# Low halves of the second block's weights made on VectorE instead of GpSimd

## The diff under test

The lane stays VectorE throughout the second block. GpSimd keeps its own work there (`gla_ke`, `gdn_am`) and loses its calls of `lows`; VectorE gets them at the same places of the woven order. `dve_rms_norm` now calls `lows` for the first unit before its reciprocal, and the row work of the delta net is split so that the first units' halves come after its first part.

```diff
@@ pe_block2
-        self.lane = "GP"
...
-        self.lane = "VE"
...
+    def dve_token_major(self, e, st):
+        for k in range(KD):
+            if k % 2 == 0:
+                self.lows(e, self.VE, st, "unit", k)
+            yield
+        yield
...
@@ dve_block2
-        self.dve_rms_norm(e, "rms2", t, U, "mix_norm_g_2", "um2", low=lambda k: self.split_low2(e, k))
-        drain(self.dve_gdn_rows(e))
-        fill = itertools.chain(iter(range(8 + 8 + 9)), self.dve_gdn_inputs(e, range(8), [t(70), t(71), t(70)]))
+        self.dve_rms_norm(e, "rms2", t, U, "mix_norm_g_2", "um2", first="blk2", low=lambda k: self.split_low2(e, k))
+        rows = self.dve_gdn_rows(e)
+        next(rows)
+        self.first_lows(e, VE, "blk2")
+        pump(self.dve_token_major(e, "gv"), rows, 1)
+        drain(rows)
+        drain(self.dve_follow(e, "gr2", range(12, 16)))
+
+        def att_inputs():
+            yield from self.dve_follow(e, "aq", range(16, 20), fine=True)
+            yield from self.dve_follow(e, "ak", range(20, 24), fine=True)
+            yield from self.dve_token_major(e, "av")
+        fill = itertools.chain(att_inputs(), self.dve_gdn_inputs(e, range(8), [t(70), t(71), t(70)]))
...
@@ dve_gdn_inputs
         for k in tiles:
+            self.lows(e, VE, "gd", k)
             yield
...
@@ dve_merge
-                yield
-                yield
+                self.lows(e, VE, "mg", br, f)
+                yield
+                yield
+                self.lows(e, VE, "mb", br, f)
...
@@ pool_block2 (pool_follow, pool_token_major, pool_gdn_inputs and pool_merge are gone)
-        self.lows(e, self.GP, "blk2", "first", 0)
-        self.first_lows(e, self.GP, "blk2")
-        drain(self.pool_token_major(e, "gv"))
-        drain(self.pool_follow(e, "gr2", range(12, 16)))
...
-        fill = itertools.chain(att_inputs(), self.pool_gdn_inputs(e, range(8)))
-        pump(self.pool_gla(e), fill, 0.85)
-        drain(fill)
+        drain(self.pool_gla(e))
         self.pool_meet(e, "met1")
-        fill = self.pool_gdn_inputs(e, range(8, 16))
-        pump(iter(range(ATT_HEADS * BLK)), fill, 0.8)
-        drain(fill)
         self.pool_meet(e, "met2")
-        fill = self.pool_merge(e, [0, 1])
-        pump(self.pool_gdn(e), fill, 1.0)
-        drain(fill)
+        drain(self.pool_gdn(e))
         self.pool_meet(e, "met3")
-        drain(self.pool_merge(e, [2]))
```

## What the kernel has to compute

```python
x = first_block(x, c, ...)      # two SwiGLU parts, RG-LRU and convolution mixer
x = second_block(x, ...)        # hybrid_layer per layer, then rmsnorm
return third_block(x, ...)      # gMLP and Mamba-2 mixer, MLP

# second block, in short
u = rmsnorm(x, mix_norm_g)
proj = u @ w_in                 # inputs of the three mixers and the gates of the merge
y = sum_i sigmoid(gate_i) * (mixer_i(proj) @ w_branch_i)
x = x + y @ w_out
x = x + swiglu(rmsnorm(x, ffn_norm_g))
```

## The kernel as it stood

| | before |
|---|---|
| time, median of 3 runs | 4193.23 us (4191.51 to 4198.72) |
| profiled execution, its own time | 4191.44 us |
| its span | 4189.6 us |
| mean granted TensorE clock | 0.929 |
| PE busy | 3663.3 us (87%) |
| DVE busy | 2116.6 us (51%) |
| ACT busy | 1456.5 us (35%) |
| POOL busy | 292.9 us (7%) |
| chain that ended last | PE 66%, DVE 22%, ACT 8% |
| low halves on DVE | 452, 547.5 us busy, mean 1211 ns |
| low halves on POOL | 76, 189.0 us busy, mean 2487 ns |

### Profiler output for the unedited kernel

One profiled execution on the slowest core, in us unless ns is written; L12 is line 12 of the kernel. 1 busy time (PEld: TensorE's weight loads), 2 busy tenths in 40 slices (PEclk: granted clock), 3 DMA queues, 4 the chain that ended last, 5 costly groups with the idle time before them and its releaser, 6 DMA issues.

```text
span 4189.6 us, 40054 instructions
## 1 busy us (share of the span) xinstructions
PE 3663.3 (87%) x15604; PEld 2828.9 (68%) x15604; DVE 2116.6 (51%) x2801; ACT 1456.5 (35%) x1815; POOL 292.9 (7%) x152
## 2 busy tenths in 40 slices
PE   7999778898999886557998899997898888798998
PEld 5886666586887565444776578884686666586886
DVE  7556799644333345543333343334537677534443
ACT  2223226423222444434221232223435455323222
POOL 3000000000000343200221100000000000000000
PEclk9999899899999988767899899999999999898999
DMA  7553112122222111001111122221121111122222
GB/s 286 186 186 105 65 59 82 61 86 76 96 96 86 61 55 41 26 25 31 33 46 43 65 81 96 96 95 63 61 91 55 51 51 51 46 96 71 96 97 74
DMA packets 94110, 331.52 MB, mean 79 GB/s; under 512 B 10448, under 2 KB 11600, under 8 KB 93664
## 3 DMA queue, kind: packets, MB, share of 16 engines
q1 hardware_dynamic: 92336, 325.68, 23.1%
q10 hardware_dynamic: 1584, 3.28, 0.2%
HBM read 326.82 MB, written 2.10 MB: 79 GB/s over the span
## 4 chain that ended last, share of the span: by engine, by line
PE 66%; DVE 22%; ACT 8%; issue 2%; DMA 0%; POOL 0%; SPq 0%; DVEq 0%; ACTq 0%; POOLq 0%
PE bank L371 16%; PE bank L372 16%; PE bank L373 16%; DVE work L1885 7%; PE bank L416 3%; DVE weight_ring_low L1691 2%; PE bank L440 2%; PE bank L442 2%; PE bank L441 2%; PE bank L375 2%; PE bank L780 2%; DVE scratch L1789 2%; DVE work L2473 1%; ACT weight_ring_high L1042 1%; DVE work L1789 1%
## 5 line engine op out<-in xcount | busy, mean ns | idle before, releaser
L371 PE MATMUL bank<-work_split,weight_ring_high 128*128 128x512 f32 x3664 | 1503.8, 410 | 114.7 <-DVE weight_ring_low L1691 93.2
L372 PE MATMUL bank<-work_split,weight_ring_high 128*128 128x512 f32 x3664 | 1451.5, 396 | 0.0
L373 PE MATMUL bank<-work_split,weight_ring_low 128*128 128x512 f32 x3664 | 1448.5, 395 | 0.0
L371 PEld LDWEIGHTS bank<-work_split,weight_ring_high 128*128 128x128 f32 x3664 | 704.6, 192 | 331.8 <-issue 100.3
L1691 DVE TENSOR_TENSOR weight_ring_low<-weight_ring,weight_ring_high 128x1024 fp32r<-128x1024 f32 (+1 forms) x452 | 547.5, 1211 | 558.2 <-ACT weight_ring_high L1042 545.2
L372 PEld LDWEIGHTS bank<-work_split,weight_ring_high 128*128 128x128 f32 x3664 | 704.9, 192 | 154.7 <-issue 16.0
L373 PEld LDWEIGHTS bank<-work_split,weight_ring_low 128*128 128x128 f32 x3664 | 702.8, 192 | 151.7
L1042 ACT ACTIVATE weight_ring_high<-weight_ring 128x1024 fp32r<-128x1024 f32 (+1 forms) x528 | 554.7, 1051 | 678.3 <-PE bank L373 474.7
L1691 POOL TENSOR_TENSOR weight_ring_low<-weight_ring,weight_ring_high 128x1024 fp32r<-128x1024 f32 x76 | 189.0, 2487 | 968.6 <-ACT weight_ring_high L1042 584.2
L440 PE MATMUL bank<-work_split,weight_ring_high 128*128 128x512 f32 x448 | 180.9, 404 | 64.9 <-DVE work_split L1778 45.0
L1885 DVE SCALAR_TENSOR_TENSOR work<-work,vector_columns 128x511 f32<-128x511 f32 (+7 forms) x264 | 194.7, 737 | 9.3
(11 more groups left out here) (333 smaller groups left out, 3337.5 us busy)
## 6 DMA issues: line engine op xcount, KB each, us to landing
weight_ring<-weights SPq DMA_DIRECT2D x504, 512.0 KB, 3.2
work<-ada_w_T SPq DMA_DIRECT2D x72, 512.0 KB, 4.2
weight_ring<-weights SPq DMA_DIRECT2D x24, 384.0 KB, 3.0
weight_ring<-weights SPq DMA_DIRECT2D x24, 256.0 KB, 2.6
work<-x SPq DMA_DIRECT2D x4, 512.0 KB, 11.5
work<-rel_rows ACTq DMA_DIRECT2D x8, 256.0 KB, 2.7
out<-work SPq DMA_DIRECT2D x1, 2048.0 KB, 6.2
constant_columns<-constants SPq DMA_DIRECT2D x1, 1408.0 KB, 8.2
```

The lines of the kernel that those rows point to most:

```text
L371: e.matmul(bank, pair(w[0], at), x, start=first, stop=False)
L372: e.matmul(bank, pair(w[0], at), x_low, start=False, stop=False)
L373: last = e.matmul(bank, pair(w[1], at), x, start=False, stop=end)
```

## A guess before measuring

TensorE bounds the second block where it has products, chains through VectorE, ScalarE and TensorE elsewhere. +2 + 3 + 10 + 12 - 12 - 4 = +11, less a little: 4193 + 9 = 4202 us, 8 in 10 between 4178 and 4224.

## Timing with the edit

The edit hardly moved the run time (+0.20%).

The changed kernel takes 4203.82 us (median of 20 runs, 4194.61 to 4205.6), the kernel before 4193.62 us (20 runs, 4188.71 to 4198.95). The ratio is 1.0020, 95% interval 1.0014 to 1.0026: slower by 0.2%, a small but measured loss.

A forecast was written before the change was run, and what follows sets the result against it.

The forecast's parts named there:

- The start: Second block's start: reciprocal waits for a high half and its low, +2.3 us; fourth unit's low behind row work, some 3 us.
- The lows are not limited by their speed: Second block: 65 low halves on GpSimd, 2.39 us each, yet TensorE waited for one only 0.2 us; placement counts.
- The serial loop of the l2 norms: TensorE's 61.3 us wait for the norms' squares contains VectorE work; eight low halves of 1.27 us add about 10 us.
- The other attention lows: Twenty more low halves on VectorE in the rest of that stage and the attention, half hidden, add about 12 us.
- the holds taken away: VectorE operations no longer lengthened by GpSimd's low halves: about -9 us on the chain and -3 in the attention.
- The merges: Merge branches of the second block: bound by TensorE, so low halves moved to VectorE there add nothing.
- The early lows of the output product: Output product's first low half is made early, no longer after the last product; TensorE starts about 4 us earlier.

## Afterwards

### Why the prediction was right, and where its terms were off

The prediction was 4202 us and the measurement 4203.82, 10.2 above the kernel before where 9 was forecast. The direction was right and so were most mechanisms; that the sum comes so close is in part luck. The places below are measured by comparing the start of each matmul in a profile with the start of the same matmul in a second profile of the kernel before. So read, the start costs 4.3 us (forecast 5), the attention stages with the l2 norms 2.6 (forecast 10), the delta net with the merges 3.4 (forecast 0), the output product -7.1 (forecast -4) and the third block 4.2 (not forecast): 6.9 with the rest. A term forecast at nothing and one that nobody forecast stand against two whose forecast was too dear.

**The main cause** of the slowdown is that VectorE, which feeds the chains that TensorE waits for, now makes the low halves of the weights ("lows") in front of its own work at the start of the block and among the l2 norms, and that the GpSimd freed of them collides with VectorE at a new place. The start costs 4.3 us of TensorE's time, the l2 norms 3.1, the delta net 3.4 (2.1 of it by the new collision) and the local attention 0.5, against 8.1 gained; with the start alone given back to GpSimd the kernel's trace was 6.6 us shorter, and its median 4200.07 us, with a ratio to the kernel before of 1.0006 (0.9996 to 1.0015) instead of 1.0020.

**The start, forecast +2 and +3, measured +4.3 together.** Right. The low ahead of the block's first reciprocal moved it from 1382.2 to 1384.0 us, in a trace that was 0.5 us ahead up to there, and TensorE stood 2.2 us for the fourth unit's low, which VectorE made only behind its row work. With the lows of the first eight units back on GpSimd the 4.3 us were gone and stayed gone.

**The lows are not limited by their speed.** Right. They take 2.39 us on GpSimd and 1.23 on VectorE, and TensorE waited 0.2 us in all for the slow ones and 2.2 for the fast ones.

**The serial loop of the l2 norms, forecast +10, measured +3.1.** The mechanism was right, the size a third. TensorE's wait for the squares there grew from 61.3 to 65.5 us. With these lows left out the stretch was 4.3 us shorter than in the changed kernel, where seven lows of 1.23 us stand in it (the forecast had eight), so about half of their time is on the chain, and the forecast put all of it there. Where the other half hides was not taken apart. It is not the gap of 4.2 us that VectorE has before each reciprocal of that loop: no low falls into it, and it is as long as before.

**The other attention lows, forecast +12, and the holds taken away, -9 and -3.** A hold is a VectorE operation made longer by a GpSimd one. Their sum was forecast at zero and measured at -1.0 in the linear attention and +0.5 in the local one, -0.5. With no lows at all the linear attention was 8.6 us shorter than before, with them on GpSimd 0.7, on VectorE 1.0: so lows cost 7.9 us there on GpSimd, where the forecast had 9, and 7.6 on VectorE. What they cost in the local attention, on either engine, no run shows. The difference that GpSimd used to hold fell from 1120 ns in the mean to 698. The Trainium skill, SBUF — State Buffer, SBUF: two separate sides, states that a VectorE operation with two SBUF inputs and a GpSimd operation that reads SBUF exclude each other for the whole instruction. By that the trace agrees: a difference that takes 0.69 us alone took up to 2.75 beside a low of GpSimd, while the operation that reads a PSUM bank (L2164) never took more than 0.69.

**The merges, forecast "bound by PE: nothing", measured +3.4.** This step failed. The sixteen lows of the first two merge branches are woven with the delta net, where TensorE does wait for VectorE's copies at each pair of heads, and the forecast asked only what the added lows would delay. With these lows back on GpSimd the loss was 0.0. On GpSimd a low had kept its masked product away from the copy; without it the product meets the copy, which takes 1.37 us for 0.43. That is 1.1 us of TensorE's time at the first pair and about 1.0 at the second. The other 1.3 at the second pair go with the place at which the granted clock falls to its lower level: one of two profiles of the kernel before loses them too, with the copy at 0.43. So 2.1 us of the 3.4 are shown to be the collision's.

**The early lows of the output product, forecast -4, measured -7.1.** Right, and too small. TensorE's wait of 4.3 us for the first low was read correctly. The forecast left out that TensorE's clock fell to its lower level, 1.2 GHz, from 2406.1 to 2412.9 us, while the wait ended at 2407.0 (the granted clock from 2395 to 2425 us was 0.89), and does not fall without the gap (1.00). At that level fourteen matmuls follow each other every 0.43 us instead of 0.23, 2.8 us in all. With the end alone made on VectorE, and all else as in the kernel before, the gain there was 7.1 as well.

**The third block, not in the forecast, +4.2.** Its code is unchanged. Its granted clock is lower at some places (0.90 against 0.95 over 70 us behind its first norm), and the profiled execution of every kernel that has the early lows at the output product loses 3.4 to 4.2 us there. Half of the output product's gain is so given back in these executions. How the one brings about the other is open, and whether it does so in each execution: with the end alone on VectorE three of ten took 4182 to 4183 us, 7 to 8 below the faster group of the kernel before, as if the whole gain were kept.

**What is left** between the 6.9 us of the two traces and the 10.2 of the medians is the mix of executions: those of either kernel lie in two groups about 8 us apart, and the changed kernel's are more often in the slower one. Two profiles of the kernel before are 6.1 us apart, 4.2 of it in the local attention, with the clock falling at other moments.

### What to carry to other kernels

An instruction moved to the engine that feeds the critical chains does not cost its full time everywhere (about half among the l2 norms here), so ask for each place what that engine is waiting for; and put nothing that has to wait in front of the one operation (here a reciprocal) that everything else waits for. Ask as well what the engine that was relieved will now do earlier, and what it will meet. Where the effects are a few microseconds in 4200, compare matmul by matmul with a second profile of the same kernel beside it: a difference of medians, or one profile, would have put 4 us of clock on the edit. And look at where the clock falls in both before a wait is put down to the operation that ended it.

### What the runs showed of the hardware

- GpSimd and VectorE hold each other up: a VectorE difference of two SBUF tiles took 0.69 us alone and 2.64 when it started 0.3 us into a GpSimd subtraction of 2.40 us. A VectorE copy with a single SBUF input was held too, 1.37 us instead of 0.43, and VectorE's lows beside GpSimd's products went up to 1774 ns from 1226. The 35 reciprocals of 128x512 took 3352 to 3354 ns in the kernel before, whatever ran beside them.
- In the last 0.9 us of a gap of 4.3 us on TensorE the clock fell, for 6.8 us; where the gap went, so did the drop, and the gain was 7.1 us instead of 4.3.
- The same wait of TensorE for a VectorE copy of 0.43 us was 1.62 us in one execution of the kernel before and 0.30 in another; in the first the clock had fallen some fifteen matmuls earlier.
- One kernel, unchanged, had the granted clock of one stretch of 70 us at 0.83 in one execution and at 0.79 in another; the two differ by 4.2 us over the local attention.
